# The last expert of a mixture-of-experts stage, copied once and placed by itself

## The chip, the cores and the metric

The kernel runs on one core of one Trainium2 chip. The metric is device time in microseconds (us), the median of the runs shown. TensorE (PE, with its weight loads as PEld), VectorE (DVE), ScalarE (ACT) and GpSimd (POOL) compute; SyncE (SP) issues the weight transfers.

## What is computed

One inference step of a two-layer encoder over 288 tokens (256 of a prompt, 32 of a running stream), all in float32. Each layer is a mixer and then a mixture of experts with a residual. The change lies in the latter:

```
def hier_moe(x, w_group, w_router, w_gate, w_up, w_down):
    # every token: best of 4 groups, best 2 of its 8 experts, gates = softmax(top 2) * p(group)
    ...
    def expert_rows(args):
        xb, e = args
        hid = jax.nn.silu(xb @ w_gate[e]) * (xb @ w_up[e])      # 1024 -> 512
        return hid @ w_down[e]                                  # 512 -> 1024
    ...
    y = jnp.zeros_like(xt).at[tok].add(y_as)                    # sum of a token's two experts
h = h + hier_moe(rmsnorm(h), ...)
```

## The kernel before, around the change

All 32 experts of a layer run, each with 32 slots for tokens; tokens beyond that go to extra passes that run only where the count asks for them. Four experts make a group of 128 slots, so a layer has eight groups. An expert's weights are three transfers of 2 MB (`wg`, `wu`, `wd`), issued by SyncE into three buffers in turn; a buffer is refilled when the expert in it has been used.

`route` (VectorE) and the start of `moe_pe` (TensorE) build two tables of slots by one-hot products: table 0 gives the token of each slot, table 1 its gate. Both are laid out as 128 slots of a group by group. When table 0 is there, GpSimd gathers the first group's token rows; when they have come, TensorE turns them and the first expert starts. `weigh` makes a group's `weight`, 128 slots by 288 tokens: a slot's gate where the token is the slot's, else 0.

For an expert TensorE runs `gate_up` (32 matmuls of 256 columns, in four strips of 32 output rows), `turn_hidden` and `down` (16 matmuls in the same strips). ScalarE makes the silu, VectorE the product (`gated`), ScalarE the copy of the turned hidden rows, and then `work` copies the expert's result. `down` leaves it as four strips of 256 columns, and the copy is four instructions that put them side by side in the 32 rows of the group's `yb` that belong to the expert. When all four experts of a group are in `yb`, `place` multiplies `weight` by `yb` for each of three tiles of tokens (128, 128 and 32), two matmuls of 512 columns each, and `add` on VectorE adds the tile to the residual `h`. Within the stage a group is placed while the next group's first expert runs. The last group has no next one: its placement and additions stand at the end of `moe_pe` and `moe_dve`, and ScalarE's norm of the next layer (or the final one) waits for them. Each float32 matmul is two instructions in the trace.

The order of work on each engine is the order of the program. Semaphores count: `y_ready` the experts copied, `placed_ps` the tiles placed, `h_added` the tiles added, `hid_ready` the products, `rt_tab` the tables.

Of the kernel before, what the change touches and what calls it, by code (L numbers as in the profile page):

```python
# [54 lines left out]
LAST_BANKS = [6, 2, 0]  # L55
# [24 lines left out]
def build(nc, ins, outs):  # L80
# [9 lines left out]
    with ctx:  # L90
# [231 lines left out]
        slot_gate = sb("slot_gate", [P, QCOLS])  # L322
        extra_e = sb("extra_e", [1, 2, EXTRA + 1], I32)
# [323 lines left out]
        def _(act):  # L647
# [195 lines left out]
            def moe_act(l):  # L843
                squares(2 * l + 1)
                act.wait_ge(S["rt_diff"], 2 * l + 1)
                nc.scalar.activation(rt_ge, rt_ge, ACT.Exp).then_inc(S["rt_exp"], 1)
                act.wait_ge(S["rt_diff"], 2 * l + 2)
                nc.scalar.activation(rt_e2, rt_e2, ACT.Exp).then_inc(S["rt_exp"], 1)
                act.wait_ge(S["route_done"], 2 * l + 2)
                def work(N, q, n, placed):  # L850

                    act.wait_ge(N["gu_ps"], n + 1)
                    need(act, N["hid_ready"], n)
                    nc.scalar.activation(sg[2 * SLOTS:], ps[0:2 * SLOTS, 2 + n % 2, 0:H2], ACT.Silu  # L854
                                         ).then_inc(N["sg_ready"], 1)
                    act.wait_ge(N["hT_ps"], n + 1)
                    need(act, N["y_ps"], n)
                    nc.scalar.activation(hidT, bank(4, 2, 2 * SLOTS), ACT.Copy).then_inc(N["hidT_ready"], 1)
                    act.wait_ge(N["y_ps"], n + 1)
                    if q == 0:  # L860
                        need(act, N["placed_ps"], placed)
                    for g in range(QUAD):
                        y_ = nc.scalar.activation(yb[SLOTS * q:SLOTS * (q + 1), 256 * g:256 * (g + 1)],  # L863
                                                  ps[SLOTS * g:SLOTS * (g + 1), 5, 0:256], ACT.Copy)
                    y_.then_inc(N["y_ready"], 1)

                for b in range(EXPERTS):
                    work(S, b % QUAD, l * EXPERTS + b, 3 * (l * QUADS + b // QUAD))
                X = extra_signals[l]
                count = act.value_load(extra_e[0:1, l, EXTRA:EXTRA + 1], min_val=0, max_val=EXTRA)  # L870
                act.wait_ge(S["placed_ps"], 3 * (l + 1) * QUADS)
# [65 lines left out]
        def _(dve):  # L937
# [371 lines left out]
            def route(l):  # L1309
# [78 lines left out]
                dve.wait_ge(S["rt_tab"], 2 * l + 2)  # L1388
                V.tensor_copy(slot_gate[:, :], ps[:, 3, 0:QCOLS]).then_inc(S["route_done"], 1)
# [11 lines left out]
            def moe_dve(l):  # L1401
# [23 lines left out]
                def add(N, n3, t, b=6):  # L1425

                    dve.wait_ge(N["placed_ps"], n3 + t + 1)
                    tt(h[0:LEN[t], t, :], h[0:LEN[t], t, :], bank(b, D_MODEL, n=2)[0:LEN[t]], ALU.add
                       ).then_inc(N["h_added"], 1)
# [3 lines left out]
                for c in range(QUADS):  # L1433
                    n4 = l * QUADS + c
                    for q in range(QUAD):
                        gated(S, QUAD * n4 + q)
                        if q == 0 and c:
                            need(dve, S["h_added"], 3 * n4 - 3)
                            for t in range(TILES):
                                add(S, 3 * n4 - 3, t)  # L1440
# [4 lines left out]
                before = 3 * ((l + 1) * QUADS - 1)  # L1445
# [108 lines left out]
        def _(pe):  # L1554
# [435 lines left out]
            def moe_pe(l):  # L1990
# [54 lines left out]
                def place(N, n3, t, b=6):  # L2045

                    if b == 6:
                        need(pe, N["h_added"], n3 + t)
                    L, n_ = LEN[t], D_MODEL // 2
                    for g in range(2):  # L2050
                        m_ = MM(ps[0:L, b + g, 0:n_], weight[:, AT[t]:AT[t] + L],  # L2051
                                yb[:, n_ * g:n_ * (g + 1)], start=True, stop=True)
                    m_.then_inc(N["placed_ps"], 1)

# [3 lines left out]
                for c in range(QUADS):  # L2058
                    n4 = l * QUADS + c
                    pe.wait_ge(S["xT_ready"], n4 + 1)  # L2060
                    for q in range(QUAD):
                        b = QUAD * c + q
                        n, s = l * EXPERTS + b, b % BUFFERS
                        loaded = 16 * (loads_before(l, s) + b // BUFFERS + 1)
                        pe.wait_ge(S[f"wg{s}"], loaded)
                        pe.wait_ge(S[f"wu{s}"], loaded)
                        gate_up(S, s, n, xT[c % 2], q)
                        if q == 0 and c:
                            pe.wait_ge(S["y_ready"], n)
                            pe.wait_ge(S["weight_ready"], n4)  # L2070
                            place(S, 3 * n4 - 3, 0)
# [4 lines left out]
                        if q == 0 and c:  # L2076
                            place(S, 3 * n4 - 3, 1)
                        pe.wait_ge(S[f"wd{s}"], loaded)
                        down(S, s, n)
                        if q == 0 and c:  # L2080
                            place(S, 3 * n4 - 3, 2)
                before = 3 * ((l + 1) * QUADS - 1)
# [87 lines left out]
            moe_pe(1)  # L2170

# [117 lines left out]
```

## Time and profile before

| | us |
|---|---|
| median of 3 runs | 1747.25 |
| lowest and highest | 1745.58, 1747.40 |
| the profiled execution | 1748.02 |
| its span | 1746.2 |

A row of the timeline gives the start in us from the span's start, the duration, the engine, the line, the operation, what it writes and reads, the shape and the count; in brackets the idle time ahead of it. The two mixture-of-experts stages run from about 489 to 964 and from 1259 to 1734 us.

### The profile page before, as it was taken

The numbers are of one execution on the slowest core, as the hardware profiler recorded it, in microseconds if no ns is written. First come the engines' busy times: TensorE is split into PE (matmuls) and PEld (weight loads), VectorE is DVE, ScalarE is ACT, GpSimd is POOL, SyncE is SP. The second block draws the span as 40 slices with busy tenths as digits, with TensorE's granted clock in tenths as the row PEclk, the third lists the DMA queues.
The fourth block names the chain that finished last, engine by engine and source line by source line (L and its number), as shares of the span: only waits on it lengthen the run. The fifth ranks groups of instructions, "written<-read, shape, count | busy, mean of one in ns | idle before, by whom it ended". The sixth has DMA issues, their size and how long they took to land.

```text
span 1746.2 us, 26730 instructions
## 1 busy us (share of the span) xinstructions
PE 1251.7 (72%) x12028; PEld 830.0 (48%) x12028; DVE 455.1 (26%) x826; ACT 371.6 (21%) x756; POOL 64.2 (4%) x66
## 2 busy tenths in 40 slices
PE   6999987889856646656665799988485565664664
PEld 5777766764443323323332578774342332332332
DVE  3456444431331101101110248612511110110111
ACT  3244122123111111111111232523121111111112
POOL 0000003200000000000000001100000000000000
PEclk9999986669878888878888899987688888788888
DMA  6243010016859999999999141034789999999993
GB/s 254 97 143 113 1 37 4 3 62 253 356 214 421 420 420 421 420 421 421 420 422 394 53 145 49 1 121 151 329 346 420 419 420 421 421 420 420 422 420 146
DMA packets 72541, 473.23 MB, mean 271 GB/s; under 512 B 5601, under 2 KB 15073, under 8 KB 53601
## 3 DMA queue, kind: packets, MB, share of 16 engines
q1 hardware_dynamic: 70112, 466.68, 65.7%
q0 software_dynamic: 2304, 4.72, 0.8%
q8 instruction: 99, 1.62, 0.4%
q14 instruction: 26, 0.21, 0.0%
HBM read 468.28 MB, written 6.77 MB: 272 GB/s over the span
## 4 chain that ended last, share of the span: by engine, by line
PE 51%; DMA 30%; SPq 7%; DVE 5%; issue 5%; ACT 2%; DVEq 0%; ACTq 0%; POOLq 0%
DMA arena<-in_wu 25%; PE ps L1578 17%; PE ps L2022 8%; SPq L439 7%; PE ps L1965 5%; PE ps L2051 4%; DMA arena<-in_wg 4%; DVE arena L948 3%; PE ps L2041 2%; PE ps L2127 1%; DVE h L948 1%; PE ps L1907 1%; PE ps L1615 1%; PE ps L1974 1%; PE ps L1831 1%
## 5 line engine op out<-in xcount | busy, mean ns | idle before, releaser
L1578 PE MATMUL ps<-uT,arena 128*128 128x288 f32 x1216 | 309.1, 414 | 0.8 <-DVE uT L948 0.8
L2022 PE MATMUL ps<-arena,xn 128*32 128x256 f32 x2048 | 164.6, 491 | 156.9 <-issue 119.2
L1578 PEld LDWEIGHTS ps<-uT,arena 128*128 128x128 f32 x1216 | 234.0, 194 | 67.1 <-issue 2.2
L2022 PE MATMUL ps<-arena,uT 128*32 128x256 f32 x2048 | 163.8, 489 | 122.5 <-issue 85.9
L948 DVE TENSOR_TENSOR uT<-uT,ps 64x256 f32<-64x256 f32 (+1 forms) x72 | 30.2, 424 | 745.7 <-ACT uT L854 679.0
L2022 PEld LDWEIGHTS ps<-arena,xn 128*32 128x32 f32 x2048 | 90.9, 140 | 233.1 <-issue 218.4
L2022 PEld LDWEIGHTS ps<-arena,uT 128*32 128x32 f32 x2048 | 90.9, 139 | 196.1 <-issue 179.5
L2041 PE MATMUL ps<-arena,uT 128*32 128x256 f32 x2048 | 125.5, 385 | 21.3 <-issue 18.2
L863 ACT ACTIVATE xn<-ps 32x256 f32<-32x256 f32 x256 | 96.0, 375 | 199.3 <-PE ps L2041 106.9
L854 ACT ACTIVATE uT<-ps 64x256 f32<-64x256 f32 x64 | 24.1, 376 | 495.1 <-PE ps L2022 495.1
L2051 PE MATMUL ps<-xn,uT 128*128 128x512 f32 (+1 forms) x192 | 92.9, 609 | 18.9 <-DVE h L948 15.6
L948 DVE TENSOR_TENSOR h<-h,ps 128x1024 f32<-128x1024 f32 (+2 forms) x60 | 66.6, 1110 | 139.0 <-PE ps L2051 91.7
L2041 PEld LDWEIGHTS ps<-arena,uT 128*32 128x32 f32 x2048 | 69.7, 110 | 63.4 <-issue 32.8
L948 DVE TENSOR_TENSOR arena<-arena 128x512 f32<-128x512 f32 (+7 forms) x108 | 76.0, 747 | 46.1 <-ACT arena L658 22.0
L1965 PE MATMUL ps<-arena 128*128 128x512 f32 x192 | 87.1, 610 | 0.5 <-issue 0.5
L1965 PEld LDWEIGHTS ps<-arena 128*128 128x128 f32 x192 | 37.4, 197 | 46.0 <-issue 45.3
L2051 PEld LDWEIGHTS ps<-xn,uT 128*128 128x128 f32 (+1 forms) x192 | 28.7, 162 | 58.2 <-issue 33.8
L2030 PE MATMUL ps<-con,uT 64*128 64x64 f32 x128 | 21.5, 249 | 39.7 <-DVE uT L948 39.7
L2030 PEld LDWEIGHTS ps<-con,uT 64*128 64x128 f32 x128 | 12.7, 138 | 69.4 <-DVE uT L948 57.2
L1042 DVE SCALAR_TENSOR_TENSOR cvt<-arena,vec,cvt 128x291 f32<-128x291 f32 x84 | 43.9, 523 | 3.0
L2127 PE MATMUL ps<-arena 128*128 128x128 f32 (+1 forms) x352 | 39.0, 270 | 7.6 <-DVE arena L948 7.6
L2127 PEld LDWEIGHTS ps<-arena 128*128 128x128 f32 (+1 forms) x352 | 37.4, 185 | 12.1 <-issue 8.6
(340 smaller groups left out, 1154.4 us busy)
## 6 DMA issues: line engine op xcount, KB each, us to landing
arena<-in_wg SPq DMA_DIRECT2D x64, 2048.0 KB, 34.5
arena<-in_wu SPq DMA_DIRECT2D x64, 2048.0 KB, 31.0
arena<-in_wd SPq DMA_DIRECT2D x64, 2048.0 KB, 34.7
arena<-in_wA SPq DMA_DIRECT2D x11, 2048.0 KB, 8.2
arena<-in_wC SPq DMA_DIRECT2D x8, 2048.0 KB, 8.9
arena<-in_w_out_ab SPq DMA_DIRECT2D x4, 2048.0 KB, 7.7
arena<-in_w_out_c SPq DMA_DIRECT2D x2, 2048.0 KB, 11.7
xn_rows<-xn SPq DMA_DIRECT2D x4, 512.0 KB, 8.4
```

What stands on the lines that cost most here:

```text
L439: sp.dma_start(dst, src).then_inc(signals[name], 16)
L854: nc.scalar.activation(sg[2 * SLOTS:], ps[0:2 * SLOTS, 2 + n % 2, 0:H2], ACT.Silu).then_inc(N["sg_ready"], 1)
L863: y_ = nc.scalar.activation(yb[SLOTS * q:SLOTS * (q + 1), 256 * g:256 * (g + 1)], ps[SLOTS * g:SLOTS * (g + 1), 5, 0:256], ACT.Copy)
L948: return V.tensor_tensor(out, a, b, op)
L1042: op = V.scalar_tensor_tensor(out, xpad[:, t, j:j + XW], wv(j), out, ALU.mult, ALU.add)
L1578: m_ = MM(ps[:, banks[t % len(banks)], 0:TOK], ring[s][:, k, (t % 4) * P:(t % 4 + 1) * P], uT[:, k, :], start=(k == 0), stop=(k == KD - 1))
L1965: m_ = MM(ps[:, 2 * i + n, :], src[:, k, AT[i]:AT[i] + P], w[:, c, 512 * n:512 * n + 512], start=(k == 0), stop=(k == 4 * groups - 1))
L2022: m_ = MM(ps[SLOTS * g:SLOTS * (g + 1), 2 + n % 2, 0:H2], x[:, k, SLOTS * q:SLOTS * (q + 1)], w[s][:, k, H2 * (g % 2):H2 * (g % 2 + 1)], s ...
L2030: t_ = nc.tensor.transpose(bank(4, 2, 2 * SLOTS)[:, m, :], hid[2 * SLOTS:, m * P:(m + 1) * P], ident[2 * SLOTS:, 2 * SLOTS:])
L2041: m_ = MM(ps[SLOTS * g:SLOTS * (g + 1), 5, 0:n_], hidT[:, m, SLOTS * src:SLOTS * (src + 1)], wdb[s][:, k, n_ * g:n_ * (g + 1)], start=(k = ...
L2051: m_ = MM(ps[0:L, b + g, 0:n_], weight[:, AT[t]:AT[t] + L], yb[:, n_ * g:n_ * (g + 1)], start=True, stop=True)
L2127: m_ = MM(bank(step_bank(m), 8, P, n=2)[0:L, hd, 0:L], a_, b_, start=True, stop=True)
```

## The change

The last expert of each layer (the fourth of the eighth group) no longer goes into `yb`. Its result is copied by one instruction, 128 partitions by 256 columns, into `last_y`, which keeps the four strips as they are. The other three of its group are placed (`place_three`, 96 rows of `yb`) and added (`add_last`) ahead of the last expert's `gate_up` and `gated`. The last expert is then placed by `place_last`: for each tile four matmuls of 256 columns, the strips of 32 rows each against the same 32 slots' weights, which `last_weight` holds once in each strip. For that, table 1 gets two columns more, the last expert's tokens and gates repeated in all four strips (48 matmuls of one column). Its tiles are placed in the order 0, 2, 1; the addition of tile 1 and that of tile 2 wait for all. Tile 2 is added by four instructions of 32 by 256. A group count `placed` replaces `3 * n4`, since a layer now has nine placements.

```
+        last_slot = sb("last_slot", [P, 2])
+        last_weight = sb("last_weight", [P, TOK])
+        last_y = xT0.rearrange("p a b -> p (a b)")[:, 0:D_MODEL // QUAD]
...
                     act.wait_ge(N["y_ps"], n + 1)
+                    if last:
+                        nc.scalar.activation(last_y, ps[:, 5, 0:256], ACT.Copy).then_inc(N["y_ready"], 1)
+                        return
...
                 dve.wait_ge(S["rt_tab"], 2 * l + 2)
+                v(V.tensor_scalar(last_slot[:, 0:1], ps[:, 3, 16:17], -1.0, None, ALU.add))
+                v(V.tensor_copy(last_slot[:, 1:2], ps[:, 3, 17:18]))
...
+                v(V.tensor_scalar(last_weight[:, :], tokens, last_slot[:, 0:1], last_slot[:, 1:2], ALU.is_equal, ALU.mult))
...
+                def add_last(n3, t):
+                    dve.wait_ge(S["placed_ps"], n3 + t + 1)
+                    if t < 2:
+                        a_ = tt(h[:, t, :], h[:, t, :], bank(LAST_BANKS[t], D_MODEL, n=2), ALU.add)
+                    else:
+                        for g in range(QUAD):
+                            cols = slice(256 * g, 256 * (g + 1))
+                            a_ = tt(h[0:SLOTS, t, cols], h[0:SLOTS, t, cols],
+                                    ps[SLOTS * g:SLOTS * (g + 1), LAST_BANKS[t], 0:256], ALU.add)
+                    a_.then_inc(S["h_added"], 1)
...
                         gated(S, QUAD * n4 + q)
...
+                        if q == QUAD - 2 and c == QUADS - 1:
+                            need(dve, S["h_added"], placed(l, c))
+                            for t in range(TILES):
+                                add_last(placed(l, c), t)
...
                 for t in range(TILES):
-                    add(S, before, t, LAST_BANKS[t])
+                    dve.wait_ge(S["placed_ps"], before + min(2 * t + 1, 3))
+                    if t < 2:
+                        h4 = h[:, t, :].rearrange("p (a b) -> p a b", a=QUAD)
+                        a_ = tt(h4, h4, ps[:, QUAD * t:QUAD * (t + 1), 0:256], ALU.add)
+                    else:
+                        for g in range(QUAD):
+                            cols = slice(256 * g, 256 * (g + 1))
+                            a_ = tt(h[0:SLOTS, t, cols], h[0:SLOTS, t, cols],
+                                    ps[SLOTS * g:SLOTS * (g + 1), QUAD + g, 256:512], ALU.add)
+                    a_.then_inc(S["h_added"], 1)
...
+                    if table == 1:
+                        for column, A in enumerate((OBm, OBg)):
+                            for k in range(6):
+                                L = LEN[k // 2]
+                                for q in range(QUAD):
+                                    m_ = MM(ps[SLOTS * q:SLOTS * (q + 1), 3, 16 + column:17 + column], OPm[0:L, k, :],
+                                            A[0:L, k, EXPERTS - 1:EXPERTS], start=(k == 0), stop=(k == 5))
                     m_.then_inc(S["rt_tab"], 1)
...
+                def place_three(t):
+                    L, b, rows = LEN[t], LAST_BANKS[t], slice(0, 3 * SLOTS)
+                    if t < 2:
+                        for g in range(2):
+                            m_ = MM(ps[0:L, b + g, :], weight[rows, AT[t]:AT[t] + L], yb[rows, 512 * g:512 * (g + 1)],
+                                    start=True, stop=True)
+                    else:
+                        for g in range(QUAD):
+                            m_ = MM(ps[SLOTS * g:SLOTS * (g + 1), b, 0:256], weight[rows, AT[t]:AT[t] + L],
+                                    yb[rows, 256 * g:256 * (g + 1)], start=True, stop=True)
+                    m_.then_inc(S["placed_ps"], 1)
+
+                def place_last(t):
+                    L, bank0 = LEN[t], 0 if t == 0 else QUAD
+                    for g in range(QUAD):
+                        rows = slice(SLOTS * g, SLOTS * (g + 1))
+                        out = ps[0:L, bank0 + g, 0:256] if t < 2 else ps[rows, bank0 + g, 256:512]
+                        m_ = MM(out, last_weight[rows, AT[t]:AT[t] + L], last_y[rows], start=True, stop=True)
+                    return m_
...
+                        if b == EXPERTS - 1:
+                            pe.wait_ge(S["y_ready"], n)
+                            pe.wait_ge(S["weight_ready"], n4 + 1)
+                            pe.wait_ge(S["h_added"], placed(l, c))
+                            for t in range(TILES):
+                                place_three(t)
                         pe.wait_ge(S[f"wg{s}"], loaded)
                         pe.wait_ge(S[f"wu{s}"], loaded)
                         gate_up(S, s, n, xT[c % 2], q)
...
                 pe.wait_ge(S["y_ready"], (l + 1) * EXPERTS)
-                pe.wait_ge(S["weight_ready"], (l + 1) * QUADS)
-                for t in range(TILES):
-                    place(S, before, t, LAST_BANKS[t])
+                pe.wait_ge(S["h_added"], before)
+                place_last(0).then_inc(S["placed_ps"], 1)
+                place_last(2)
+                place_last(1).then_inc(S["placed_ps"], 2)
...
+def placed(l, c):
+    return 3 * (l * (QUADS + 1) + c)
```

## Rows read from the trace of the kernel before

**Rows 1.** The page: transfer share in 40 slices of the span, in tenths.

```profile
DMA  6243010016859999999999141034789999999993
```

**Rows 2.** The page: the chain that ended last, by engine and line.

```profile
DMA arena<-in_wu 25%; PE ps L1578 17%; PE ps L2022 8%; SPq L439 7%; PE ps L1965 5%; PE ps L2051 4%; DMA arena<-in_wg 4%; DVE arena L948 3%; PE ps L2041 2%; PE ps L2127 1%; DVE h L948 1%; PE ps L1907 1%; PE ps L1615 1%; PE ps L1974 1%; PE ps L1831 1%
```

**Rows 3.** The chain in order of time, first layer's tail: start, duration, what.

```profile
905.49 34.47 DMA arena<-in_wg
939.95 5.03 issue
```

**Rows 4.** Timeline, tail of the first layer's experts, from the third expert's copies.

```profile
939.35 1.53 ACT L863 ACTIVATE xn<-ps 32x256 f32<-32x256 f32 x4 [2.09 <-PE ps L2041]
944.98 6.59 PE L2022 MATMUL ps<-arena,xn 128*32 128x256 f32 x64 [5.69 <-issue]
...
953.33 1.93 PE L2041 MATMUL ps<-arena,uT 128*32 128x256 f32 x32 [0.41 <-issue]
955.32 1.53 ACT L863 ACTIVATE xn<-ps 32x256 f32<-32x256 f32 x4 [2.09 <-PE ps L2041]
...
956.90 5.54 PE L2051 MATMUL ps<-xn,uT 128*128 128x512 f32 x12 [1.64 <-ACT xn L863]
...
959.00 1.22 DVE L948 TENSOR_TENSOR h<-h,ps 128x1024 f32<-128x1024 f32 x1 [6.47 <-PE ps L2051]
...
962.48 1.21 DVE L948 TENSOR_TENSOR h<-h,ps 32x1024 f32<-32x1024 f32 x1 [0.61 <-PE ps L2051]
```

**Rows 5.** Timeline, the same place in the second layer.

```profile
1710.29 1.53 ACT L863 ACTIVATE xn<-ps 32x256 f32<-32x256 f32 x4 [2.09 <-PE ps L2041]
1715.44 5.35 PE L2022 MATMUL ps<-arena,xn 128*32 128x256 f32 x64 [5.21 <-issue]
```

**Rows 6.** Busy time by stretch, first tail; PEclk is the granted clock.

```profile
core 0: us, PE busy (x) PEld busy (x) DVE busy (x) ACT busy (x) POOL busy (x), PEclk, DMA share, GB/s
...
936.00:940.00 4.00, 2.27 (x34) 1.32 (x34) 0.42 (x1) 0.96 (x4) 0.00 (x0) 1.00 0.97 402
940.00:945.00 5.00, 0.02 (x3) 0.05 (x5) 0.00 (x0) 0.86 (x3) 0.00 (x0) 0.91 1.04 429
945.00:948.00 3.00, 3.00 (x32) 1.59 (x36) 0.00 (x0) 0.00 (x0) 0.00 (x0) 0.50 1.04 438
```

**Rows 7.** Timeline, single rows that price the new operations.

```profile
905.36 1.98 PE L2051 MATMUL ps<-xn,uT 128*128 128x512 f32 x4
...
915.20 3.66 PE L2022 MATMUL ps<-arena,xn 128*32 128x256 f32 x64 [0.93 <-issue]
...
461.22 1.70 DVE L948 TENSOR_TENSOR h<-h,ps 32x256 f32<-32x256 f32 x4 [0.36 <-PE ps L1974]
...
984.60 0.41 ACT L912 ACTIVATE arena<-ps 128x288 f32<-128x288 f32 x1 [3.47 <-PE ps L1578]
...
1229.65 1.87 PE L1947 MATMUL ps<-wrt,uT 128*128 128x36 f32 x16
...
289.66 0.75 PE L1756 MATMUL ps<-uT,arena 32*32 32x32 f32 x64 [0.86 <-DVE uT L948]
```

**Rows 8.** Last down weights, both layers: issue (timeline), and issue to landing.

```profile
915.73 1.24 SPq L439 DMA_DIRECT2D arena<-in_wd  x1
...
arena<-in_wd SPq DMA_DIRECT2D x1, 2048.0 KB, 34.2
...
1685.90 1.24 SPq L439 DMA_DIRECT2D arena<-in_wd  x1
...
arena<-in_wd SPq DMA_DIRECT2D x1, 2048.0 KB, 34.4
```

**Rows 9.** Timeline, first layer: both tables, the token rows, the gather, the turn.

```profile
486.42 1.84 PE L2006 MATMUL ps<-uT 128*32 128x13 f32 x96 [7.72 <-DVE uT L948]
...
488.54 0.70 DVE L1408 TENSOR_SCALAR uT<-con 128x128 f32<-128x128 f32 x3
489.18 1.20 POOL L617 DMA_INDIRECT xn<-xn_rows,gidx  x1 [5.09 <-DVE slot_gate L1389]
493.57 1.97 PE L2013 MATMUL ps<-con,xn 128*128 128x128 f32 x8 [5.30 <-DMA xn<-xn_rows,gidx]
```

More of the change, by code:

```diff
@@ L54 @@
 STEP_AT = [2 * HEADS + j * (2 * HEADS - 1) // (len(HG_STEPS) - 1) for j in range(len(HG_STEPS))]
-LAST_BANKS = [6, 2, 0]
+LAST_BANKS = [6, 0, 2]
 NOWHERE = 1.0e6
@@ L849, in moe_act, with work @@
                 act.wait_ge(S["route_done"], 2 * l + 2)
-                def work(N, q, n, placed):
+                def work(N, q, n, placed, last=False):
                     act.wait_ge(N["gu_ps"], n + 1)
@@ L867, in moe_act @@
                 for b in range(EXPERTS):
-                    work(S, b % QUAD, l * EXPERTS + b, 3 * (l * QUADS + b // QUAD))
+                    work(S, b % QUAD, l * EXPERTS + b, placed(l, b // QUAD), b == EXPERTS - 1)
                 X = extra_signals[l]
                 count = act.value_load(extra_e[0:1, l, EXTRA:EXTRA + 1], min_val=0, max_val=EXTRA)
-                act.wait_ge(S["placed_ps"], 3 * (l + 1) * QUADS)
+                act.wait_ge(S["placed_ps"], placed(l + 1, 0))
                 with act.If(count > 0):
@@ L1437, in moe_dve @@
                         if q == 0 and c:
-                            need(dve, S["h_added"], 3 * n4 - 3)
+                            need(dve, S["h_added"], placed(l, c - 1))
                             for t in range(TILES):
-                                add(S, 3 * n4 - 3, t)
+                                add(S, placed(l, c - 1), t)
+                        if q == QUAD - 2 and c == QUADS - 1:
+                            need(dve, S["h_added"], placed(l, c))
+                            for t in range(TILES):
+                                add_last(placed(l, c), t)
                         if q == 0:
@@ L1444, in moe_dve @@
                             xT_evac(S, n4 + 1, xT[(c + 1) % 2])
-                before = 3 * ((l + 1) * QUADS - 1)
+                before = placed(l, QUADS)
                 dve.wait_ge(S["h_added"], before)
                 for t in range(TILES):
-                    add(S, before, t, LAST_BANKS[t])
+                    dve.wait_ge(S["placed_ps"], before + min(2 * t + 1, 3))
[8 more added lines that the diff above has]
+                    a_.then_inc(S["h_added"], 1)
                 X = extra_signals[l]
@@ L2043, in down, with place @@
                     m_.then_inc(N["y_ps"], 1)
-                def place(N, n3, t, b=6):
-                    if b == 6:
-                        need(pe, N["h_added"], n3 + t)
+                def place(N, n3, t):
+                    need(pe, N["h_added"], n3 + t)
                     L, n_ = LEN[t], D_MODEL // 2
                     for g in range(2):
-                        m_ = MM(ps[0:L, b + g, 0:n_], weight[:, AT[t]:AT[t] + L],
+                        m_ = MM(ps[0:L, 6 + g, 0:n_], weight[:, AT[t]:AT[t] + L],
                                 yb[:, n_ * g:n_ * (g + 1)], start=True, stop=True)
                     m_.then_inc(N["placed_ps"], 1)
+                def place_three(t):
[16 more added lines that the diff above has]
+                    return m_
                 pe.wait_ge(S["xgathered"], 16 * (l * QUADS + 1))
@@ L2070, in moe_pe @@
                             pe.wait_ge(S["weight_ready"], n4)
-                            place(S, 3 * n4 - 3, 0)
+                            place(S, placed(l, c - 1), 0)
                         if q == 1 and c + 1 < QUADS:
@@ L2076, in moe_pe @@
                         if q == 0 and c:
-                            place(S, 3 * n4 - 3, 1)
+                            place(S, placed(l, c - 1), 1)
                         pe.wait_ge(S[f"wd{s}"], loaded)
@@ L2080, in moe_pe @@
                         if q == 0 and c:
-                            place(S, 3 * n4 - 3, 2)
-                before = 3 * ((l + 1) * QUADS - 1)
+                            place(S, placed(l, c - 1), 2)
+                before = placed(l, QUADS)
                 pe.wait_ge(S["y_ready"], (l + 1) * EXPERTS)
-                pe.wait_ge(S["weight_ready"], (l + 1) * QUADS)
-                for t in range(TILES):
-                    place(S, before, t, LAST_BANKS[t])
+                pe.wait_ge(S["h_added"], before)
+                place_last(0).then_inc(S["placed_ps"], 1)
+                place_last(2)
+                place_last(1).then_inc(S["placed_ps"], 2)
                 X = extra_signals[l]
```

4 lines of the change are left out of this document (2 added, 2 removed).

## The prediction

> **What bounds the kernel now.** I read the page's slices first. The transfer share stands at 9 tenths through both mixture-of-experts stages and between 0 and 8 elsewhere [rows 1], so there the kernel waits for weights, not for arithmetic. The chain of what ended last says the same by line: 25% of the span is the transfer of in_wu, the largest entry [rows 2]. Nothing in the change touches a byte of those transfers, so what it is worth lies at the two ends of the stage: the routing ahead of it and the tail behind its last transfer. The chain in order of time shows where the tail begins: the last expert's gate weights land at 939.95 us and the chain then has 5.03 us that no engine explains [rows 3], which is the up weights' own 2 MB at the stage's rate; TensorE starts at 944.98, when they are there [rows 4].
>
> From there everything is serial. In the first layer [rows 4]: the third expert's four copies end at 940.88 (939.35 + 1.53), TensorE is idle until 944.98, gate and up take 6.59, the down product starts 1.76 after them and takes 1.93, four copies take 1.53, and the placement starts 0.05 behind their end, at 956.90; from the end of the copies (956.85) to the end of the last addition (963.69) it is 6.84. In the second layer [rows 5] the copies of the third end at 1711.82, gate and up start at 1715.44 and take 5.35. The rest of that tail repeats the first one.
>
> The clock view [rows 6] explains why gate and up take 6.59 here: the granted clock was 1.00 (2.4 GHz) while TensorE did the third expert's down product, fell during the idle stretch (0.91 as a mean over 940 to 945) and stood at 0.50 (1.2 GHz) when the last expert came. The same 64 instructions at full clock, right behind a placement, took 3.66 [rows 7].
>
> **The change, part by part.**
>
> *The group's first three, placed while the last weights are awaited.* It fills the idle stretch, and TensorE then has no pause before the last expert. Start: 940.88 + 0.05 = 940.93. Tiles 0 and 1 are two matmuls of 512 columns each, four instructions; four took 1.98 with their end [rows 7], and twelve took 5.54 [rows 4], so four more cost 1.78: 3.76. Tile 2 is four matmuls of 256 columns in four column strips, the shape of gate and up, 8 x 3.66/64 = 0.46. Sum 4.22, end 945.15: gate and up start 0.2 late. In the second layer 1711.87 + 4.22 = 1716.1 against 1715.44: 0.6 late. Only 96 rows are fed instead of 128; I take no price for that or against it. TensorE would then go into gate and up at full clock, 3.66 instead of 6.59 and 5.35: a gain of 2.9 and 1.7. Net **2.7 and 1.1 us**. Bounds: clock not kept, a loss of 0.2 and 0.6; no delay at all, 2.9 and 1.7.
>
> Is anything late next? The down weights: issued at 915.73 and 34.2 under way, they land at 949.9; 34.4 after 1685.90 it is 1720.3 [rows 8]. The down product would start at 945.15 + 3.66 + 1.76 = 950.6, and at 1716.1 + 3.66 + 1.76 = 1721.5. They are in time by 0.6 and 1.2, the smallest margin of the whole sum. On VectorE the three new additions stand ahead of the last expert's gating: tile 0 is placed at 942.9, its 1.22 and tile 1's (from about 944.8) end at 946.0, tile 2's four additions of 32 x 256 take 1.70 [rows 7] to 947.7; gating is wanted at 948.8 + 0.4. Hidden, by 1.5; were that cover gone, it would cost up to that sum's overrun and no more. No transfer waits for the last gate and up, and the wait for the third's copies that now stands ahead of it is over at 940.9, 4 us before its weights.
>
> *One copy instead of four.* Four took 1.53, 0.38 each, for 32 x 256 [rows 4]; one over 128 partitions and 256 columns is a single such instruction, and a 128 x 288 one took 0.41 [rows 7]. Gain **1.15 us in each layer**. Neither bound is far: 1.1 to 1.2.
>
> *Placing the last expert alone.* Four matmuls of 32 rows and 256 columns for each tile of 128 tokens, in four row strips and four banks. Streamed columns are as before (4 x 256 = 2 x 512). If the strips run one after another, a tile costs 1.78, as four instructions of before do. If they run four at once, as column strips do, it is 8 instructions at 3.66/64: 0.46. No row of before shows row strips with weights 128 wide. What each instruction does need is its weights, 128 wide, and where only these set the pace, 16 instructions took 1.87, 0.117 each [rows 7]: 0.94. I take 0.94: the matmuls overlap, the weight loads don't. Tile 2 is 32 x 32 strips, and 64 instructions of those took 0.75 [rows 7], so I take the 0.46 that its 256 columns cost in column strips. I allow 0.15 for each of two changes of shape, a guess that no row prices.
>
> Now the additions. Before, the first began at 959.00, 2.10 after the placement's start; 1.78 of that is pace, 0.32 the way to VectorE. From the copy's end: tile 0 is placed and seen at 0.05 + 0.94 + 0.32 = 1.31 and added by 2.53; all three are placed at 0.05 + 0.94 + 0.46 + 0.94 + 0.30 + 0.32 = 3.01; tile 1, which waits for all, is added by 4.23; tile 2 is now four additions, 1.70 instead of 1.21: 5.93. Against 6.84: a gain of **0.9 in each layer**. With 0.46 for every tile it would be 4.97 (gain 1.9), with 1.78 for every tile 8.9 (loss 2.1), with 1.78 for the wide tiles alone 7.6 (loss 0.8).
>
> Here the Trainium skill's TensorE: Matmul & The Clock Gate (Part 3, Measured speedup vs the span model) has a figure: four row strips of 512 columns run 3.07 times as fast as one after another. By it, an estimate, a wide tile costs 1.78/3.07 = 0.58, and the whole would come out 1.5 us earlier than my sum; no run here shows it yet. Against the change speaks TensorEngine Tiling (Array Packing), Key Properties: a change of tiling mode drains the engine; the page gives no price. In the trace, twelve instructions with one such change among them took 5.54, no more than three times the 1.98 of four without one, so none of a size shows.
>
> *The routing.* The second table gains 48 one-column matmuls, 96 instructions. The 96 of before took 1.84 [rows 9], so the count lands 1.84 later, at 490.1, and VectorE has three small operations more, the widest 128 x 288, about 0.8 in all by the 0.23 that each of three 128 x 128 ones took [rows 9]. The gather has been released by the first table, was issued at 489.18, and TensorE takes its rows at 493.57 [rows 9]. With the 0.70 of the token rows and the copy of the gates behind it, the added work ends about 491.9. Cost nothing, hidden by the gather with 1.7 us to spare; without that cover 1.84 + 0.8 a layer.
>
> **The sum.** 2.7 + 1.15 + 0.9 = 4.75 in the first layer, 1.1 + 1.15 + 0.9 = 3.15 in the second, 7.9 in all. What follows the first stage starts from its end, so I let 4.75 carry through. The profiled execution had a span of 1746.2 and took 1748.02, with 1.8 around it; it becomes 1740.1. It was 0.8 above the median of 1747.25, so the median becomes **1739.4**.
>
> **The rivals.**
> *Row strips four at once.* For: column strips do (0.057 an instruction against 0.213 of its own streaming). Against: a load 128 wide. 0.97 more in each layer: 1737.5. The Trainium skill's 3.07 would give 1737.9, close by.
> *The clock or the down weights take the gain back.* The last gate and up stay at 1.2 GHz, or its down weights land as late as its old start. For: margins of 0.6 and 1.2. Against: the clock stood at 1.00 up to the idle stretch, and a gate and up behind a placement ran in 3.66. Loses 4.6: 1744.0; in one layer alone about 1742. This is also the case in which the early placement does not do what it is for.
> *Row strips one after another.* 1742.7, or 1745.4 if the third tile's are too. For: nothing of this shape has run. Against: both other kinds of strips overlap [rows 7].
> *The routing shows.* 2.64 twice: 1744.7. Against: the gather is 3.4 us later than the new table.
> *The early placement runs at 1.2 GHz, and gate and up with it.* 4.22 becomes 8.4, the last expert starts 4.4 and 4.9 late, and nothing is won on it: against 2 x (1.15 + 0.9) the kernel ends 5.2 later, 1752.4. It decides from an early placement of 5.9 us upward, where the delays eat all that the copy and the additions give. Against: 1.00 in the down product that stands 1.6 us ahead of it, and the placement of before began after the same pause and ran at full pace.
>
> **How the numbers follow.** Forecast 0.40, four at once 0.27, clock or weights 0.13, one after another 0.09, routing 0.04, slow early placement 0.04, the rest scattered 0.03. 0.2%, 3.5 us, is about what a measurement of this kernel tells from no change: faster means below 1743.8. Forecast and four at once lie there, half of the two next (in one layer, or the wide tiles alone), and some of the rest: 0.81. Slower, the last rival: 0.04. Same 0.15. The range runs from 1736.0 (four at once, and no delay of gate and up) to 1744.0; above lie the last rivals with their worse halves.
>
> **What would show it.** Between the third's copies and the last gate and up, the early placement's 8 matmuls, 16 instructions, from about 940.9 to 945.1, and a granted clock of 1.00 after them. The last gate and up 3.7 us long. One copy of 0.4. Eight instructions of the first placed tile within about 0.9 (0.5 and 1.8 are the rivals). The last addition 5.9 after the copy. Wrong would be: gate and up above 5, its down product starting at the landing of its weights, or the first turned rows after the gather later than now.

## The result, and the profile after

The changed kernel took 1738.26 us, the kernel before on the same chip 1746.70 (medians of six runs each); the ratio on record is 0.9945, 95% interval 0.9925 to 0.9966 (the quotient of these two medians is 0.9952, inside that interval). Run again beside the second group of the experiments below, it was 0.9935 (0.9908 to 0.9962). The forecast was 1739.4, with 1736.0 to 1744.0 as its range.

The profiled execution has a span of 1738.6 us. Single executions of either kernel differ by several us, so I read the gain from stretches within the two stages, not from the spans. The first layer's tail in the timeline after, the rows that answer to [rows 4]:

```profile
942.09 1.53 ACT L869 ACTIVATE xn<-ps 32x256 f32<-32x256 f32 x4 [2.09 <-PE ps L2083]
...
943.67 3.70 PE L2101 MATMUL ps<-xn,uT 96*128 96x512 f32 x8 [1.64 <-ACT xn L869]
...
947.30 0.64 PE L2105 MATMUL ps<-xn,uT 96*32 96x256 f32 x8
...
948.16 3.66 PE L2064 MATMUL ps<-arena,xn 128*32 128x256 f32 x64 [0.22 <-issue]
...
953.19 0.28 ACT L861 ACTIVATE uT<-ps 128x128 f32<-128x128 f32 x1 [0.94 <-PE ps L2072]
...
953.57 1.93 PE L2083 MATMUL ps<-arena,uT 128*32 128x256 f32 x32 [0.41 <-DMA arena<-in_wd]
955.56 0.38 ACT L864 ACTIVATE uT<-ps 128x256 f32<-128x256 f32 x1 [2.09 <-PE ps L2083]
955.99 0.31 PEld L2115 LDWEIGHTS ps<-uT,last_weight 32*128 32x128 f32 x8 [0.97 <-ACT uT L864]
955.99 1.92 PE L2115 MATMUL ps<-uT,last_weight 32*128 32x256 f32 x24 [0.49 <-ACT uT L864]
956.64 0.15 PEld L2115 LDWEIGHTS ps<-uT,last_weight 32*32 32x32 f32 x8 [0.33 <-issue]
956.85 3.97 DVE L954 TENSOR_TENSOR h<-h,ps 128x1024 f32<-128x1024 f32 x6 [4.08 <-PE ps L2115]
957.20 0.31 PEld L2115 LDWEIGHTS ps<-uT,last_weight 32*128 32x128 f32 x8 [0.41 <-issue]
```

The early placement (L2101, L2105) begins 0.05 behind the third expert's copies and ends at 947.94, 4.27 in all. Gate and up start 0.22 later and take 3.66. The last expert is one copy of 0.38. Its 24 placing instructions take 1.92: the second tile's weights load 0.65 after the first one's, the third group's 0.56 after that. VectorE starts 0.86 after that placement's start and is done at 960.82.

The second layer, where [rows 5] showed 5.35 for gate and up:

```profile
1712.98 3.66 PE L2064 MATMUL ps<-arena,xn 128*32 128x256 f32 x64 [0.34 <-issue]
...
1720.38 0.38 ACT L864 ACTIVATE uT<-ps 128x256 f32<-128x256 f32 x1 [2.09 <-PE ps L2083]
...
1720.82 1.92 PE L2115 MATMUL ps<-uT,last_weight 32*128 32x256 f32 x24 [0.49 <-ACT uT L864]
...
1721.67 3.97 DVE L954 TENSOR_TENSOR h<-h,ps 128x1024 f32<-128x1024 f32 x6 [4.08 <-PE ps L2115]
```

Busy time by stretch in the first tail of the changed kernel (after the range: its length, then busy us and count of PE, PEld, DVE, ACT and POOL, the granted clock, the transfer share and GB/s). The clock stands at 1.00 where [rows 6] had 0.50:

```profile
940.00:944.00 4.00, 2.26 (x33) 1.42 (x34) 0.00 (x0) 1.49 (x4) 0.00 (x0) 1.00 1.00 411
944.00:948.00 4.00, 3.94 (x16) 1.30 (x14) 1.81 (x2) 0.00 (x0) 0.00 (x0) 1.00 1.04 426
948.00:952.00 4.00, 3.66 (x64) 2.39 (x64) 2.20 (x5) 0.13 (x1) 0.00 (x0) 1.00 1.03 434
```

The last weights of that layer, as in [rows 8], first their issue in the timeline:

```profile
916.13 1.20 SPq L442 DMA_DIRECT2D arena<-in_wu  x1
...
917.38 1.24 SPq L442 DMA_DIRECT2D arena<-in_wd  x1
```

and then, in the view of the transfers, the time from issue to landing, the last column:

```profile
arena<-in_wu SPq DMA_DIRECT2D x1, 2048.0 KB, 31.9
...
arena<-in_wd SPq DMA_DIRECT2D x1, 2048.0 KB, 35.8
```

Up lands at 948.03 (916.13 + 31.9), 0.1 behind the end of the early placement: gate and up waited for their weights and not for the placement. Down lands at 953.18, and its product starts at 953.57, 0.10 behind the copy of the turned hidden rows (953.19 + 0.28). The kernel before had the same 0.10 from that copy, whose row in its timeline is

```profile
952.95 0.28 ACT L858 ACTIVATE uT<-ps 128x128 f32<-128x128 f32 x1 [0.94 <-PE ps L2030]
```

to the 953.33 of [rows 4]. So the copy released the product, though the bracket names the transfer. The transfer landed 0.3 ahead of the copy's end: later by more than that, and it would set the end.

The routing, the rows that answer to [rows 9]: the added 96 instructions took 1.79, and the added weights (`last_weight`) ended 1.9 before TensorE took the gathered rows.

```profile
488.35 1.85 PE L2041 MATMUL ps<-uT 128*32 128x13 f32 x96 [8.35 <-DVE uT L954]
...
490.13 1.79 PE L2048 MATMUL ps<-uT 128*32 128x1 f32 x96
491.12 1.19 POOL L620 DMA_INDIRECT xn<-xn_rows,gidx  x1 [5.09 <-DVE gidx L1393]
...
493.32 0.43 DVE L1418 TENSOR_SCALAR last_weight<-uT,last_slot 128x288 f32<-128x288 f32 x1
495.65 1.97 PE L2055 MATMUL ps<-con,xn 128*128 128x128 f32 x8 [3.73 <-DMA xn<-xn_rows,gidx]
```

**Stretches.** I cut each stage of every run at the same events of its timeline: the start of the turn of the first gathered rows, the first silu, the end of the last gate and up (taken as 0.06 before the last silu), the end of the last expert's copies, and the end of the last addition. In us, first layer / second layer:

| run | turn to first silu | to end of last gate and up | to end of copies | to last addition | stage |
|---|---|---|---|---|---|
| before | 10.1 / 10.9 | 447.9 / 446.5 | 5.28 / 5.64 | 6.84 / 6.83 | 470.1 / 469.9 |
| after | 11.0 / 10.8 | 445.2 / 445.3 | 4.13 / 4.12 | 4.88 / 4.88 | 465.2 / 465.1 |
| kept clock | 10.9 / 11.0 | 445.5 / 445.7 | 5.27 / 7.01 | 6.84 / 6.84 | 468.5 / 470.5 |
| early placement only | 11.0 / 10.8 | 445.2 / 445.1 | 5.27 / 5.27 | 10.96 / 11.16 | 472.4 / 472.3 |
| the same, 128 rows | 10.3 / 10.7 | 444.9 / 445.1 | 5.27 / 5.27 | 6.84 / 6.83 | 467.4 / 468.0 |
| kept clock, 32 rows | 11.1 / 11.0 | 452.4 / 449.2 | 5.28 / 7.18 | 6.83 / 6.84 | 475.5 / 474.2 |
| third tile, one addition | 10.2 / 10.1 | 445.3 / 445.4 | 4.13 / 4.13 | 4.38 / 4.38 | 464.0 / 464.0 |
| warm at the gather | 8.5 / 10.6 | 444.6 / 443.9 | 4.13 / 4.13 | 4.87 / 4.87 | 462.1 / 463.5 |
| one addition and warm | 7.9 / 7.6 | 444.4 / 444.8 | 4.12 / 4.13 | 4.39 / 4.38 | 460.8 / 460.9 |
| changed, again | 11.3 / 10.8 | 446.9 / 445.3 | 4.13 / 4.12 | 4.87 / 4.88 | 467.2 / 465.2 |

Each row is one execution. After against before: the stages are 4.95 and 4.75 shorter, and the stretch between them is 299.72 in both. Ahead of the first stage the execution after was 2.1 later; in these ten runs that stretch went from 487.6 to 498.9, and the whole times scatter with it.

### The profile page after: what moved, and what is told of

Same layout as the page of the kernel before. It is cut to its first block, busy times and chain, and to the rows that moved or that the text cites. A ratio compares the mean times of both kernels' runs of the same rounds, so it can differ in the third digit from the quotient of the medians.

```text
span 1738.6 us, 27248 instructions
## 1 busy us (share of the span) xinstructions
PE 1248.9 (72%) x12276; PEld 828.8 (48%) x12276; DVE 466.0 (27%) x850; ACT 368.9 (21%) x750; POOL 64.2 (4%) x66
## 4 chain that ended last, share of the span: by engine, by line
PE 50%; DMA 30%; SPq 7%; issue 6%; DVE 6%; ACT 2%; DVEq 0%; ACTq 0%; POOLq 0%
DMA arena<-in_wu 23%; PE ps L1613 17%; PE ps L2064 8%; SPq L442 7%; PE ps L2000 5%; DMA arena<-in_wg 4%; PE ps L2092 3%; DVE arena L954 3%; DMA arena<-in_wd 2%; PE ps L2083 2%; PE ps L2197 1%; DVE h L954 1%; PE ps L1942 1%; PE ps L1650 1%; PE ps L2009 1%
## 5 line engine op out<-in xcount | busy, mean ns | idle before, releaser
L2064 PE MATMUL ps<-arena,uT 128*32 128x256 f32 x2048 | 156.7, 473 | 126.2 <-issue 93.6
L2083 PE MATMUL ps<-arena,uT 128*32 128x256 f32 x2048 | 127.2, 389 | 21.8 <-issue 15.7
L954 DVE TENSOR_TENSOR h<-h,ps 128x1024 f32<-128x1024 f32 (+2 forms) x78 | 75.2, 970 | 146.1 <-PE ps L2092 76.8
L2092 PE MATMUL ps<-xn,uT 128*128 128x512 f32 (+1 forms) x168 | 81.9, 610 | 15.6 <-DVE h L954 15.6
L2092 PEld LDWEIGHTS ps<-xn,uT 128*128 128x128 f32 (+1 forms) x168 | 25.1, 163 | 48.3 <-issue 28.1
```

Of the source, the lines that this page charges most:

```text
L954: return V.tensor_tensor(out, a, b, op)
L2064: m_ = MM(ps[SLOTS * g:SLOTS * (g + 1), 2 + n % 2, 0:H2], x[:, k, SLOTS * q:SLOTS * (q + 1)], w[s][:, k, H2 * (g % 2):H2 * (g % 2 + 1)], s ...
L2083: m_ = MM(ps[SLOTS * g:SLOTS * (g + 1), 5, 0:n_], hidT[:, m, SLOTS * src:SLOTS * (src + 1)], wdb[s][:, k, n_ * g:n_ * (g + 1)], start=(k = ...
L2092: m_ = MM(ps[0:L, 6 + g, 0:n_], weight[:, AT[t]:AT[t] + L], yb[:, n_ * g:n_ * (g + 1)], start=True, stop=True)
```

## The experiments

Each was timed against the kernel before on the same chip, five rounds. The kept clock, the early placement only, the third tile in one addition and the warm gather ran on one chip; the 128 rows, the 32 rows, the run of both together and the changed kernel again on a second. Only ratios of one group stand side by side.

**Keeping the clock, and nothing else.** The kernel before, with unused matmuls in the idle stretch.

```
+                        if b == EXPERTS - 1:
+                            pe.wait_ge(S["y_ready"], n)
+                            pe.wait_ge(S["h_added"], 3 * n4)
+                            for g in (0, 1, 0, 1, 0):
+                                MM(ps[:, 6 + g, :], weight[:, 0:P], yb[:, 512 * g:512 * (g + 1)], start=True, stop=True)
                         pe.wait_ge(S[f"wg{s}"], loaded)
```

> The kernel before, with five matmuls of 512 columns on TensorE between the third expert's copies and the last expert's weights, in each layer; their results are not used, nothing else is changed. Theory (the early placement gains by the clock that it keeps up): granted clock 1.00 over the last gate and up, 3.66 us long instead of 6.59 and 5.35, the tail from the landing of its up weights to the last addition about 2.9 and 1.7 us shorter than before, the kernel about 4.6 us faster (ratio 0.9974). Rival (the long gate and up came from the transfers still landing beside it, and the gain is that three quarters of the placing were moved ahead): gate and up stay at 5.3 to 6.6 us, ratio 1.000.

Measured: ratio 0.9982 (0.9965 to 1.0000; the quotient of the medians is 0.9999), so the whole time alone shows little. Its timeline, the unused matmuls, gate and up, and the down product of the second layer:

```profile
941.49 4.56 PE L2069 MATMUL ps<-xn,uT 128*128 128x512 f32 x10 [1.64 <-ACT xn L863]
945.98 3.66 PE L2022 MATMUL ps<-arena,xn 128*32 128x256 f32 x64
...
1719.82 3.32 PE L2041 MATMUL ps<-arena,uT 128*32 128x256 f32 x32 [0.41 <-issue]
```

and by stretch, the first layer's gate and up and the second layer's down product, the granted clock being the third figure from the end:

```profile
946.00:949.70 3.70, 3.64 (x65) 1.96 (x64) 0.00 (x0) 0.00 (x0) 0.00 (x0) 1.00 1.01 427
...
1719.80:1723.20 3.40, 3.32 (x32) 1.68 (x32) 0.00 (x0) 0.02 (x1) 0.00 (x0) 0.56 0.00 0
```

Gate and up took 3.66 in both layers, and the stretch up to their end fell to within 0.4 of the changed kernel's, with not one addition moved and the same transfers landing beside it. The rival is out. The time gained less than the 4.6 that the forecast's two gains of 2.9 and 1.7 come to: gate and up started behind the unused work, and in the second layer the clock fell over the down product after all, which took 3.32 instead of 1.93. So the filling kept the clock over gate and up, but not to the end of the tail.

**The early placement without the single copy and the strips.**

```
-                        rows = slice(SLOTS * g, SLOTS * (g + 1))
-                        ... four matmuls a tile, last_weight and last_y, one strip of 32 rows each
+                    L, b, rows = LEN[t], (6, 2, 0)[t], slice(3 * SLOTS, 4 * SLOTS)
+                    for g in range(2):
+                        m_ = MM(ps[0:L, b + g, :], weight[rows, AT[t]:AT[t] + L], yb[rows, 512 * g:512 * (g + 1)], ...)
```

> The changed kernel with the last expert put back to four copies into its 32 rows and placed from these 32 rows alone, two matmuls of 512 columns a tile, one row strip; no added columns in the routing table. Theory: the last gate and up 3.66 us, but from the end of the four copies to the last addition still 6.8 us as before, since columns and not rows set a placement's price; ratio about 0.9974, equal to that of the kept clock alone. Rival (moving three experts ahead makes the last placement shorter): the stretch from copies to last addition well below 6.8, and a ratio below that of the kept clock. What the changed kernel gains beyond this one is then the single copy and the strips, 1.15 + 1.95 us in each layer.

Measured: 1.0022 (1.0002 to 1.0042), slower than before. Gate and up took 3.64 in both layers, as the theory had it, but for the last placement both theory and rival missed. From copies to last addition it was 11 us, not 6.84 and not less. The timeline's row of that placement:

```profile
960.38 9.66 PE L2095 MATMUL ps<-xn,uT 32*128 32x512 f32 x12 [1.64 <-ACT xn L869]
```

and the busy time by stretch there, the granted clock being the third figure from the end:

```profile
960.30:962.00 1.70, 1.62 (x3) 0.66 (x4) 0.00 (x0) 0.03 (x1) 0.00 (x0) 0.86 0.92 390
962.00:964.00 2.00, 2.00 (x4) 0.93 (x3) 0.81 (x1) 0.00 (x0) 0.00 (x0) 0.50 0.70 299
964.00:966.00 2.00, 2.00 (x3) 0.40 (x2) 0.41 (x1) 0.00 (x0) 0.00 (x0) 0.50 0.40 164
```

TensorE was never idle in it, and yet the granted clock fell to 0.50 within its first 1.7 us. The twelve instructions stream as many columns as those of [rows 4], which took 5.54.

**The same over 128 rows.** The other three experts' weights are zero in a copy of the weights, so that the sum is the same.

```
+                    if N is S and c == QUADS - 1:
+                        r_ = slice(3 * SLOTS, P)      # last_weight is zero elsewhere
+                        v(V.tensor_scalar(last_weight[r_, :], tokens[r_], slot_token[r_, c:c + 1], ...))
...
-                        m_ = MM(ps[0:L, b + g, :], weight[rows, AT[t]:AT[t] + L], yb[rows, 512 * g:512 * (g + 1)], ...)
+                        m_ = MM(ps[0:L, b + g, :], last_weight[:, AT[t]:AT[t] + L], yb[:, 512 * g:512 * (g + 1)], ...)
```

> As the kernel with the early placement only, but the last expert is placed over all 128 rows, with zero weights for the other three's rows, so the result is the same. In the run before, with 32 rows, the granted clock fell to 0.50 within that placement and twelve instructions took 9.7 us instead of 5.5. Theory (the clock fell because one row strip was all that TensorE did): with 128 rows the clock stays at 1.00, twelve instructions take 5.5, copies to last addition 6.8, and the kernel equals the one that only keeps the clock, ratio about 0.998. Rival (the clock falls for want of work ahead of that placement, whatever its rows): 9 us again and a ratio above 1.000.

Measured: 0.9976 (0.9954 to 0.9998). The same place in its timeline:

```profile
945.55 3.64 PE L2051 MATMUL ps<-arena,xn 128*32 128x256 f32 x64
...
954.52 5.54 PE L2100 MATMUL ps<-xn,last_weight 128*128 128x512 f32 x12 [1.64 <-ACT xn L869]
```

and by stretch:

```profile
954.00:960.00 6.00, 5.48 (x12) 1.80 (x12) 2.44 (x2) 0.46 (x2) 0.00 (x0) 1.00 0.71 300
```

In this placement only the rows differ (and that the weights come from the copy), and the 4 us are gone, in both layers. So the loss of the run before was the clock under a single strip of 32 rows, and the early placement by itself gains 0.24% (the whole of the ratio's distance from 1). The unused matmuls gained 0.18% on the other chip, with an interval that ends at 1.0000; the stretches up to the end of gate and up agree better, 444.9 and 445.1 here, 445.5 and 445.7 there.

**The unused matmuls with 32 rows.**

```
-    MM(ps[:, 6 + g, :], weight[:, 0:P], yb[:, 512 * g:512 * (g + 1)], start=True, stop=True)
+    MM(ps[:, 6 + g, :], weight[0:SLOTS, 0:P], yb[0:SLOTS, 512 * g:512 * (g + 1)], start=True, stop=True)
```

> The kernel before with the five unused matmuls in each layer's idle stretch reduced to 32 rows; their columns and their number are those of the run with 128 rows. Theory (work on one row strip does not hold the clock): the granted clock falls in them or behind them, the last gate and up take 5 to 6.6 us again, from the first silu to the end of the last gate and up 446.5 to 448 us instead of 445.5, ratio 1.000. Rival (any matmuls hold it): 3.66 us and 445.5.

Measured: 1.0028 (1.0005 to 1.0051). Timeline of the first layer:

```profile
943.37 8.45 PE L2069 MATMUL ps<-xn,uT 32*128 32x512 f32 x10 [1.64 <-ACT xn L863]
951.75 6.48 PE L2022 MATMUL ps<-arena,xn 128*32 128x256 f32 x64
```

and by stretch:

```profile
943.30:951.70 8.40, 8.34 (x10) 2.96 (x10) 0.00 (x0) 0.01 (x1) 0.00 (x0) 0.53 1.03 431
951.70:958.30 6.60, 6.52 (x65) 2.88 (x64) 0.00 (x0) 0.00 (x0) 0.00 (x0) 0.56 0.89 377
```

The clock fell in them, as the theory had it, and they ran 8.45 instead of 4.56, so that gate and up started late as well. The stretch up to their end came out longer than the 446.5 to 448 expected: 452.4 and 449.2. In the second layer the clock fell later: it was still 1.00 over the first 2.5 us of the unused matmuls, and 0.84 over all of them.

```profile
1718.50 5.39 PE L2069 MATMUL ps<-xn,uT 32*128 32x512 f32 x10 [1.64 <-ACT xn L863]
```

```profile
1718.50:1723.80 5.30, 5.30 (x10) 1.87 (x10) 0.00 (x0) 0.00 (x0) 0.00 (x0) 0.84 0.58 231
```

Gate and up behind them took 6.48 and 6.15. The first layer is the forecast's slow rival, made by hand: work ahead of gate and up at 1.2 GHz and gate and up mostly at the same (0.56). The kernel ends later than before.

**The third tile in one addition.**

```
-  out = ... else ps[rows, bank0 + g, 256:512]
+  out = ... else ps[0:L, bank0 + g, 256:512]
-  (four additions of 32 x 256)
+  h4 = h[0:SLOTS, t, :].rearrange("p (a b) -> p a b", a=QUAD)
+  a_ = tt(h4, h4, ps[0:SLOTS, QUAD:2 * QUAD, 256:512], ALU.add)
```

> The changed kernel with the last expert's third tile put by all four row strips into the first 32 partitions of four banks, so that one addition of 32 x 1024 takes the place of four of 32 x 256. Theory (row strips that share their output partitions overlap as the wide tiles do, in different banks): the third tile's eight instructions still within about 0.6 us, the last addition ends about 0.5 us earlier, from the copy 4.4 instead of 4.9; ratio about 0.0006 below the changed kernel's, too little to be told by time. Rival (strips with one output column group run one after another): the third tile takes up to 1.8 us, tile 1's addition starts up to 1.2 later and nothing is won.

Measured: 0.9921 (0.9895 to 0.9947), an interval that holds the changed kernel's ratio too. Its timeline:

```profile
948.49 1.92 PE L2113 MATMUL ps<-uT,last_weight 32*128 32x256 f32 x24 [0.49 <-ACT uT L864]
...
949.34 3.48 DVE L954 TENSOR_TENSOR h<-h,ps 128x1024 f32<-128x1024 f32 x3 [4.08 <-PE ps L2113]
```

The 24 instructions still take 1.92: strips that share their output partitions, in different banks, overlap just as well, and from the copies the additions end 0.5 sooner. The theory holds; the time alone doesn't show it.

**A clock kept through the gather.** The same thought at the other end of the stage: the first expert also ran at the low clock (the turn 1.97, gate and up 6.2 and 6.0 after).

```
+                def warm(count):
+                    for _ in range(count):
+                        MM(ps[:, 7, 0:256], ones, con[:, C_TRIU:C_TRIU + 256], start=True, stop=True)
+                warm(6)                                  # ahead of the tables
...
+                warm((4, 6)[l])                          # ahead of the gathered rows
                 pe.wait_ge(S["xgathered"], 16 * (l * QUADS + 1))
```

> The changed kernel with unused matmuls of 256 columns on TensorE in the routing: six ahead of the tables, and four (first layer) or six (second) between the tables and the gathered rows. Theory (the stretch from the gather to the first expert's end sets when the stream of weights starts, and it ran at the low clock): the turn 1.16 instead of 1.97 us, the first gate and up 3.7 instead of 6.2 and 6.0, the whole about 6.5 us faster than the changed kernel (ratio to before about 0.991). Rival (three experts' weights are there already, so the first one's length is made up before the transfers are): first gate and up 3.7, but the time of the changed kernel, 0.9945.

Measured: 0.9898 (0.9877 to 0.9919). First gate and up of the first layer, then turn and gate and up of the second:

```profile
493.49 3.66 PE L2069 MATMUL ps<-arena,uT 128*32 128x256 f32 x64 [1.43 <-issue]
...
1251.46 1.16 PE L2060 MATMUL ps<-con,xn 128*128 128x128 f32 x8 [1.38 <-DMA xn<-xn_rows,gidx]
1254.05 6.58 PE L2069 MATMUL ps<-arena,uT 128*32 128x256 f32 x64 [1.43 <-issue]
```

The changed kernel was not timed on this chip; the stretches tell more than the ratio. Less than half came. In the first layer it was 2.5 us up to the first silu, all from gate and up, as the turn still took 1.97. In the second the turn gained 0.8, but gate and up lost 0.55 (6.58 for 6.03), as the clock fell between the two: it was 1.00 over 1250.0 to 1252.7 and 0.50 over 1254 to 1257. The rival is not borne out: the stretch behind the first silu is no longer than after's.

**Both, with three more unused matmuls between the turn and gate and up.**

```
+                warm(3)
                 pe.wait_ge(S["route_done"], 2 * l + 2)
```

Ahead of the second layer's gathered rows stand eight instead of six.

> The changed kernel with the third tile in one addition, and with unused matmuls in the routing: six ahead of the tables, four (first layer) or eight (second) ahead of the gathered rows, and three of 256 columns between the turn and the first gate and up, where the run without these lost the clock in the second layer. Theory: first gate and up 3.7 us in both layers, from the turn to the first silu 8.5 us instead of 10.8, copy to last addition 4.4, the whole about 5.5 us below the changed kernel of the same call (0.003 of the ratio). Rival (what is won at the first expert is waited for at the weights again): the first silu earlier, but the stretch from it to the last gate and up longer by as much.

Measured: 0.9892 (0.9862 to 0.9922), 1726.15 us, against 0.9935 and 1735.49 for the changed kernel on the same chip. First gate and up of both layers:

```profile
490.35 3.66 PE L2067 MATMUL ps<-arena,uT 128*32 128x256 f32 x64
...
1250.23 3.66 PE L2067 MATMUL ps<-arena,uT 128*32 128x256 f32 x64
```

Turn to first silu is 3.1 to 3.2 shorter than after in both layers, more than the 2.3 expected, and the stretch behind it is no longer for that. The rival falls: what is won at the first expert is not waited for again. The fourth expert's transfer starts when the first gate and up free their buffer: it was issued at 494.06, 0.05 behind their end, and at 505.29 in the run after, 0.06 behind their end there. All six runs of this version (up to 1730.23) lie below all eight of the changed kernel beside it (from 1731.20). Its ratio is the lowest here, but against the 0.9898 of the warm gather, on the other chip, nothing can be told.

**The changed kernel again.**

> The changed kernel itself, on the chip of these runs, so that the others can be held against it. From the first run: first silu to the end of the last gate and up 445.2, from there to the end of the copy 4.1, to the last addition 4.9 in each layer, ratio 0.9945. Theory: these three stretches repeat within 0.3 us; what differs between runs lies ahead of the first stage and at the first expert.

Measured: 0.9935 (0.9908 to 0.9962). In the second layer the three stretches repeat, and in the first the two behind the last gate and up; the one up to their end does not (446.9 for 445.2). Its timeline:

```profile
943.58 0.64 PE L2105 MATMUL ps<-xn,uT 96*32 96x256 f32 x8
946.03 5.33 PE L2064 MATMUL ps<-arena,xn 128*32 128x256 f32 x64 [1.81 <-issue]
```

and the stretch from the third expert's copies to 1.7 us into gate and up:

```profile
943.20:947.70 4.50, 2.69 (x27) 1.11 (x29) 2.85 (x6) 0.00 (x0) 0.00 (x0) 0.82 1.01 421
```

Here the early placement ended at 944.22, 1.81 before the weights, and the clock fell over gate and up after all: 5.33, and 1.7 us given back. In the other three tails of the changed kernel, gate and up began 0.22 to 0.35 behind the early placement and took 3.66. The variants with an early placement above have ten more such tails: there it was 0 to 0.77, and gate and up took 3.64 to 3.66 in every one.

## Why the prediction was right, and where it was off

Point by point:

- *The kept clock*, 2.7 and 1.1 net of the delay: measured as 447.9 to 445.2 and 446.5 to 445.3, so 2.7 and 1.2. The two runs that do this alone (unused matmuls; early placement over 128 rows) show this stretch at 444.9 to 445.7, so the cause is shown: the clock, not the moved additions. That the net came out so close is in part luck. The forecast took off 0.2 and 0.6 because the early placement would end behind the landing of the weights. It ended ahead of it, and gate and up began 0.13 and 0.12 behind the landing, against 0.10 and 0.08 before. What was taken off instead is that in this execution the up weights landed 0.2 and 0.45 later after the first silu than before; whether the change has a part in that is open. The rival that this gain is taken back came true in one of the four layers profiled of the changed kernel, by 1.7 us.
- *One copy*, 1.15: 5.28 to 4.13 in the first layer, as forecast, and 5.64 to 4.12 in the second. The 0.37 more are not the copy: in the second layer before, the last gating started 0.45 behind the silu, after 0.08.

```profile
1720.85 0.38 ACT L854 ACTIVATE uT<-ps 64x256 f32<-64x256 f32 x1 [9.02 <-PE ps L2022]
1721.68 0.42 DVE L948 TENSOR_TENSOR uT<-uT,ps 64x256 f32<-64x256 f32 x1 [14.18 <-ACT uT L854]
```

The prediction let the rest of the second tail repeat the first one, and missed this. The two runs of the unused matmuls, in which VectorE also has no addition ahead of that gating, have 0.46 there; in all runs with the early additions it is 0.08 to 0.09. So it goes with them, but in the first layer it is 0.08 to 0.09 in every run, and the reason is open.
- *Placing and additions*, 0.9 forecast, 1.96 measured (6.84 to 4.88) in each layer. This is the term that was mis-sized, and the rival with four strips at once was right with its 4.97. The step that failed is "the matmuls overlap, the weight loads don't": eight weight loads of 32 rows by 128 columns took 0.31 in all, where I had let each cost 0.117. A wide tile takes 0.65 up to the next one's first load, not 0.94. Of the 0.30 guessed for two changes of shape nothing shows either: the three tiles took 1.92 together, where 0.94 + 0.46 + 0.94 + 0.30 had been forecast. The first addition thus began 0.91 after the copy, and VectorE worked on from there: 0.91 + 3.97 = 4.88. By the factor of 3.07 in the Trainium skill's TensorE: Matmul & The Clock Gate (Part 3, Measured speedup vs the span model) I had estimated 0.58 for a wide tile; the trace's 0.65 is nearer to that than to my choice.
- *The additions* were priced right one by one: two of 1.22 and four of 0.42. Back to back they took 3.97, 0.15 less than these add up to.
- *The down weights* were in time by 0.6 in the forecast of the first layer and by 0.4 in fact, *the routing* cost nothing, with 1.9 to spare for the 1.7 forecast.
- *The sum*: 4.75 and 3.15 forecast for the stages, 4.95 and 4.75 measured. The first layer's looks exact only because its first expert took 0.9 more than before (11.0 for 10.1). In the runs without the added routing that stretch scatters as far, from 10.1 to 11.1, so they show no part of the change in it; from the first silu on, the layers gained 5.8 and 4.7, against 4.75 and 3.15. That the median of 1738.26 is near the forecast of 1739.4 therefore says less than it seems: single executions of the changed kernel lie between 1732 and 1744, and by the terms the gain was underestimated in both layers.

What was not tried is the single copy and the strips without an early placement. The stretches of the runs above divide the gain without it; that gate and up would then run at the low clock, as before the change, is expected and not shown.

## What to carry to other kernels

Where a stage ends on its last transfer, look at what TensorE does just before that transfer lands. Here an idle stretch of 4 us there cost twice, once idle and once in the low clock of the work behind it, and work put into it paid through the clock even where its results were not used. The same held where the stage begins on a gather. Look in the trace whether the filling still runs when the transfer lands, and what the granted clock did in the filling itself: here one strip of 32 rows lost it.

## What the runs showed of the hardware that I had not expected

In both kernels in which TensorE worked on one strip of 32 rows alone, back to back, the granted clock fell in that work: in one it was 0.86 and 0.73 as a mean over the first 1.7 and 2.0 us of the two layers and 0.50 from then on; in the other 0.53 over 8.4 us in the first layer, while in the second it stood at 1.00 for 2.5 us before it fell. The same instructions over 128 rows kept 1.00 in all four tails. Four strips of 32 rows at once, 1.92 us long, kept 1.00. Weight loads into different row strips overlap: eight of 128 columns in 0.31 us, where sixteen of full height took 1.87 [rows 7]. A pause of 1.8 us behind the early placement was followed by the fall of the clock in one layer, pauses of up to 0.77 us in the thirteen other tails were not. The pause of 1.6 us behind a down product was in no tail of these runs followed by a fall where the work behind it had 96 or 128 rows.
